# Experts, overflow turns and last stage in one block, with the sample tile in float32 on four column quarters

**Profile.** The page is one execution under the profiler, slowest core; times in us unless marked ns, Lnnn a source line. Parts: engine busy times, 40 slices in busy tenths (PEclk is TensorE's granted clock), DMA queues, the critical chain, the costliest instruction groups (busy, mean ns, idle before and its releaser), DMA issues. The chain is left out here.

```text
span 1366.5 us, 18490 instructions
## 1 busy us (share of the span) xinstructions
PE 1291.0 (94%) x6698; PEld 951.6 (70%) x6698; DVE 866.5 (63%) x787; ACT 779.8 (57%) x887; POOL 201.5 (15%) x207
## 2 busy tenths in 40 slices
PE   7999999999999999888999999999999999964998
PEld 3777666764665566556877777788777778843886
DVE  5444411223455677464888888888888888846554
ACT  5434311123555567445877787778777877735453
POOL 3000100000000000011222222222222222200000
PEclk9999999999999999999999999999999999986999
DMA  8767557461120011395799999999999999813552
GB/s 298 271 224 244 210 198 229 130 216 47 47 88 30 23 47 47 155 362 225 318 368 372 370 385 388 388 377 370 374 368 370 372 385 379 356 60 127 207 207 109
DMA packets 63866, 332.66 MB, mean 243 GB/s; under 512 B 12543, under 2 KB 12831, under 8 KB 49838
## 3 DMA queue, kind: packets, MB, share of 16 engines
q1 hardware_dynamic: 45374, 281.29, 53.3%
q0 software_dynamic: 18432, 50.56, 10.1%
HBM read 309.08 MB, written 39.74 MB: 255 GB/s over the span
## 5 line engine op out<-in xcount | busy, mean ns | idle before, releaser
L1354 DVE TENSOR_TENSOR w_lo<-w_gate,w_hi 128x2048 fp32r<-128x2048 f32 x64 | 146.5, 2292 | 32.7 <-ACT w_hi L1350 32.7
L1354 DVE TENSOR_TENSOR w_lo<-w_down,w_hi 128x2048 fp32r<-128x2048 f32 x64 | 146.3, 2286 | 12.5 <-ACT w_hi L1350 12.5
L1152 DVE TENSOR_TENSOR_SCAN keep<-keep 128x512 f32<-128x512 f32 (+3 forms) x96 | 88.6, 964 | 88.2 <-ACT beta L1079 88.2
L1354 DVE TENSOR_TENSOR w_lo<-w_up,w_hi 128x2048 fp32r<-128x2048 f32 x64 | 143.5, 2284 | 0.0
L1350 ACT ACTIVATE w_hi<-w_down 128x2048 fp32r<-128x2048 f32 x64 | 122.4, 1913 | 0.0
L1350 ACT ACTIVATE w_hi<-w_up 128x2048 fp32r<-128x2048 f32 x64 | 122.2, 1911 | 0.0
L1350 ACT ACTIVATE w_hi<-w_gate 128x2048 fp32r<-128x2048 f32 x62 | 118.4, 1911 | 0.0
L1365 PE MATMUL p_g<-w_hi,xeT_hi 128*128 128x512 f32 x256 | 104.1, 407 | 2.5 <-DVE xeT_lo L1573 2.5
L1365 PE MATMUL p_y<-w_hi,hiddenT_hi 128*128 128x512 f32 x256 | 104.0, 406 | 2.1 <-DVE hiddenT_lo L1599 2.1
L425 PE MATMUL p_z<-w_in_hi,xT_hi 128*128 128x512 f32 x256 | 105.6, 412 | 0.0
L1365 PE MATMUL p_u<-w_hi,xeT_hi 128*128 128x512 f32 x256 | 102.7, 401 | 0.0
(11 more groups left out here) (267 smaller groups left out, 2542.2 us busy)
## 6 DMA issues: line engine op xcount, KB each, us to landing
w_gate<-in_w_experts SPq DMA_DIRECT2D x32, 2048.0 KB, 12.9
w_up<-in_w_experts SPq DMA_DIRECT2D x32, 2048.0 KB, 15.7
w_down<-in_w_experts SPq DMA_DIRECT2D x32, 2048.0 KB, 8.1
v_sb<-in_cache_kT SPq DMA_DIRECT2D x64, 256.0 KB, 6.7
w_in_raw<-in_cache_v SPq DMA_DIRECT2D x64, 256.0 KB, 4.1
xT_raw<-in_xT_all POOLq DMA_DIRECT2D x16, 512.0 KB, 5.3
y_loaded<-expert_rows SPq DMA_DIRECT2D x8, 1024.0 KB, 6.9
x_res<-in_x_all POOLq DMA_DIRECT2D x9, 512.0 KB, 5.4
```

What stands on the lines that cost most here:

```text
L1152: ins = dve.tensor_tensor_scan(out=row, data0=row, data1=row, initial=first, op0=ALU.mult, op1=ALU.bypass)
L1354: dve.tensor_tensor(out=w_lo[slot][:], in0=chunk_of(c, par), in1=w_hi[slot][:], op=ALU.subtract).then_inc(lo_ready, 1)
```

**Old kernel.**

| what | value |
|---|---|
| three runs | 1370.26, 1370.70, 1371.39 us; median 1370.7 |
| the profiled execution | 1368.36 us, its span 1366.5 |
| PE busy | 1291.0 us (94%) |
| PEld busy | 951.6 us (70%) |
| DVE busy | 866.5 us (63%) |
| ACT busy | 779.8 us (57%) |
| POOL busy | 201.5 us (15%) |
| HBM traffic | 255 GB/s over the span |
| mean granted clock of PE | 0.974 of full |

**Computes.**

```
h = h + mixed @ w_out;   m = rmsnorm(h, g_ffn)
h = h + sum over the row's two experts e of gate * (silu(m @ w_gate[e]) * (m @ w_up[e])) @ w_down[e]
gate = sigmoid(rmsnorm(h, g_ple) @ w_ple_gate)      # 1024 x 1024
h = h + gate * (p @ w_ple_proj)                     # p: rows x 256, w_ple_proj: 256 x 1024
```

**Modification.** The overflow turns and the last stage move into the experts' block, as functions that each engine calls behind its experts. Both block ends between them go, and the buffers of the last stage are laid out one by one over experts' buffers, with waits for the last use of each. Four of the nine tiles of p times `w_ple_proj` (5 to 8) leave the routing block; SP loads their `p` and `w_ple_proj` again late in the experts, ACT and DVE split them, PE multiplies them behind expert 31, ACT copies them into SBUF (`pp_end`) instead of DRAM. The sample tile's gate product is made in another form: its 32 first columns (8 used) times `g_ple`, in float32, by the raw weights, on four column quarters of PE, whose sums a product with `ple_sum4` adds up. PE waits for the sigmoid instead of DVE's multiplication. The last stage is written out without a loop. `...` marks what is left out.

```diff
+PP0 = 5
+PT0 = (PP0 - 1) * P
+PT1 = SEQ - PT0
...
-                for T in range(4, T_ALL):          # routing block: PE's pp_product, ACT's pp_copy
+                for T in range(4, PP0):
...
+        p_nt = pb(p5, "p_nt", 2 * CHUNK)
+        p_pp = pb(p5, "p_pp", 2 * CHUNK)
+        p_qr = [pb(p5, "p_quarters0"), None]
+        p_gt = pb(p5, "p_gt", 2 * CHUNK)
+        p_qr[1] = pb(p5, "p_quarters1")
+        x_smp = sb(p5, "samples_times_g", [P, KD, 32])
...
             @block.sync                            # experts' block, behind L1423
+                sp.wait_ge(lo_ready, place_of(last, 3) + 1)
+                sp.dma_start(wp2_raw[:].rearrange("p k n -> p (k n)"), A["w_ple_proj"]).then_inc(s_wp, 16)
+                sp.wait_ge(chunk_used, UP_LAST + RING)
+                sp.dma_start(pT2_raw[:].rearrange("p k n -> p (k n)"), A["p_T1"]).then_inc(s_pt, 16)
+                over_sp(sp)
+                ple_sp(sp)
...
+                over_pool(pool)                    # behind the two waits for the scatters
+                pool.sem_inc(y_stored, 1)
...
+                over_pe(pe)
+                ple_pe(pe)
...
                     if last:                       # ACT, expert 31 (DVE has the two low parts)
+                        act.wait_ge(s_wp, 32)
+                        act.activation(wp2_hi[:], wp2_raw[:], ACT.Copy).then_inc(p_hi, 1)
+                        act.wait_ge(s_pt, 32)
+                        act.activation(pT2_hi[:], pT2_raw[:], ACT.Copy).then_inc(p_hi, 1)
                         copy_y(e, par, None)
...
+        def ple_pe(pe):
...
+            pe.wait_ge(p_lo, 4)
+            for T in range(PP0, T_ALL):
+                pp_product(T)                      # from tile 6 on waits for ACT's copy of the tile before
+            transposes(0, 0)
+            pe.wait_ge(y_a, E_ALL)
+            def samples():
+                pe.wait_ge(xs_ready, 1)
+                pe.wait_ge(s_ple, 32)
+                for n in range(2):
+                    for r in range(2):
+                        for q in range(4):
+                            k = 4 * r + q
+                            ins = pe.matmul(p_qr[n][32 * q:32 * q + 32, :], x_smp[:, k, :], weight(n, k)[0], start=(r == 0), stop=(r == 1))
+                    ins.then_inc(q_done, 1)
+                transposes(1, 1)
+                pe.wait_ge(pp_copied, T_ALL)
+                pe.wait_ge(y0_zero, 4)
+                for n in range(2):
+                    cs = slice(n * CHUNK, (n + 1) * CHUNK)
+                    pe.wait_ge(q_copied, n + 1)
+                    pe.matmul(p_gt0[:, cs], ple_sum4[:], q_sb[:, cs], start=True, stop=True).then_inc(gt_done, 1)
...
+                    if T > 1:
+                        pe.wait_ge(sg_ready, T * 2 - 1 + n)
...
+            split_hi(0, range(3))                  # ACT, ple_act
+            pp_copy(5)
+            split_hi(0, range(3, 6))
+            pp_copy(6)
+            split_hi(0, range(6, KD))
+            split_hi(1, range(1))
+            pp_copy(7)
+            split_hi(1, range(1, 3))
+            stats(0, 0)
+            pp_copy(8)
+            split_hi(1, range(3, KD))
+            for n in range(2):
+                cs = slice(n * CHUNK, (n + 1) * CHUNK)
+                act.wait_ge(q_done, n + 1)
+                act.activation(q_sb[:, cs], p_qr[n][:], ACT.Copy).then_inc(q_copied, 1)
...
+            split_lo(0, range(KD))                 # DVE, ple_dve, behind the two memsets
+            dve.wait_ge(chunk_used, ALL_CHUNKS + RING)
+            dve.memset(ple_sum4[:], 0.0).then_inc(y0_zero, 1)
...
+            combine(0, 0, 1)
+            split_lo(1, range(3))
+            norm(0, 0)                             # tile 0: x_smp from p_nt times g_ple, no low part
+            split_lo(1, range(3, KD))
```

More of the change, by code:

```diff
@@ L914, in _ @@
                     sp.dma_start(m_dram.rearrange("(t p) n -> p t n", p=P)[:, :, D:MW], h_rs_rows[:]).then_inc(s_rs, 16)
-                for T in range(T_ALL):
+                for T in range(PP0):
                     sp.wait_ge(pp_copied, T + 1)
@@ L1132, in _ @@
                     act.activation(w_hi[c][:], w_g[0][:, KC * c:KC * c + KC, :], ACT.Copy).then_inc(hi_ready, 1)
-                for T in range(4, T_ALL):
+                for T in range(4, PP0):
                     pp_copy(T)
@@ L1315, in build @@
         w_lo = [sb(p4, f"w_lo{i}", [P, KC, CHUNK], F32R) for i in range(RING)]
-        x_hi = [sb(p4, f"xeT_hi{i}", [P, KD, P], F32R) for i in range(2)]
-        x_lo = [sb(p4, f"xeT_lo{i}", [P, KD, P], F32R) for i in range(2)]
+        x_hi, x_lo = [], []
+        for i in range(2):
+            x_hi.append(sb(p4, f"xeT_hi{i}", [P, KD, P], F32R))
+            x_lo.append(sb(p4, f"xeT_lo{i}", [P, KD, P], F32R))
         act_g = sb(p4, "silu_gate", [P, F])
@@ new lines, in build @@
+        p5 = ExitStack()
+        assert nc.sbuf_base == at_ple
+        over_wp = ExitStack()
+        o5 = [sb(over_wp, f"out{i}", [P, D]) for i in range(2)]
+        over_wp.close()
+        wp2_hi = sb(p5, "w_ple_proj_hi2", [P, PLE // P, D], F32R)
+        over_raw = ExitStack()
+        wp2_raw = sb(over_raw, "w_ple_proj2", [P, PLE // P, D])
+        over_raw.close()
+        wp2_lo = sb(p5, "w_ple_proj_lo2", [P, PLE // P, D], F32R)
+        wg_hi = [sb(p5, f"w_ple_gate_hi{n}", [P, KD, CHUNK], F32R) for n in range(2)]
@@ new lines, in build @@
+        pp_end = sb(p5, "ple_parts", [P, T_ALL - PP0, D])
+        pp = [sb(p5, f"ple_part{i}", [P, D]) for i in range(2)]
+        pT2_hi = sb(p5, "pT_hi2", [P, PLE // P, PT1], F32R)
+        over_raw = ExitStack()
+        pT2_raw = sb(over_raw, "pT_raw2", [P, PLE // P, PT1])
+        over_raw.close()
+        pT2_lo = sb(p5, "pT_lo2", [P, PLE // P, PT1], F32R)
+        sg = sb(p5, "sigmoid_gate", [P, D])
+        junk5 = sb(p5, "squares_of_h2", [P, D], BF16)
+        st5 = [sb(p5, f"stats5_{i}", [P, 4]) for i in range(2)]
@@ new lines, in build, with weight, loads, turns @@
+        s_o = [sem("out_stored0"), sem("out_stored1")]
+        def weight(n, k):
+            return (w_g, w_u)[n][0][:, k, :], wg_hi[n][:, k, :], wg_lo[n][:, k, :], g_ple_c[:, k:k + 1]
+        def loads(T, i, par):
+            return T // 2 + 1 if i is None else (i + 1 if par else i + 2)
+        def turns(eng, body, ahead=None):
+            n = eng.value_load(over[0:1, 0:1], min_val=0, max_val=N_OVER)
+            with eng.If(n > 0):
+                if ahead:
+                    ahead()
+                with eng.Fori(0, n) as v:
+                    body(v)
@@ new lines, in over_sp, with ahead, body @@
+        def over_sp(sp):
+            def ahead():
+                sp.wait_ge(chunk_used, ALL_CHUNKS + RING)
+                sp.wait_ge(y_a, E_ALL)
+                sp.wait_ge(p_lo, 4)
+                for i in range(2):
+                    sp.wait_ge(s_ys[i], 16 * (E_ALL // 2))
+                sp.dma_start(o_c3[:], A["c_route"]).then_inc(v_c, 16)
+                sp.wait_ge(v_set, 2)
+            def body(v):
+                sp.wait_ge(v_pool, v * POOL_STEPS + 1)
+                e = sp.value_load(over[0:1, bass.ds(v + 1, 1)], min_val=0, max_val=E_ALL - 1)
+                load_part(sp, bass.ds(e, 1), 0, w_g[1], v_w)
+                load_part(sp, bass.ds(e, 1), 1, w_u[1], v_w)
+                load_part(sp, bass.ds(e, 1), 2, w_d[1], v_w)
+            turns(sp, body, ahead)
```

682 lines of the change are left out of this document (338 added, 344 removed).

**Predicted.** PE was taken to set the pace in the experts, with idle gaps before and behind them. Gains of 5.8 + 15.2 + 2.0 = 23.0 took 1368.36 to 1345.4 profiled, 1347.7 median; range of 8 in 10: 1338.5 to 1357.

**Effect.** Faster: a run takes 1.6% less time than it did.

| | before | after |
|---|---|---|
| median of the runs beside each other | 1371.05 us (4 runs, 1370.26 to 1372.85) | 1350.28 us (4 runs, 1345.15 to 1352.40) |
| profiled execution, its span | 1368.36, 1366.5 us | 1345.15, 1343.3 us |
| granted clock, mean | 0.974 | 0.986 |

The ratio is 0.9841, 95% interval 0.9820 to 0.9862: 20.8 us faster. Forecast were 1347.7 for the median and 1345.4 for the profiled execution.

The account below looks back on a forecast made before the run.

Parts of the forecast that it names:

- What bounds the kernel: PE sets the pace in the experts, which stay unchanged; the gain lies in PE's idle gaps before and behind them.
- Part 1, 5.8 us: End of routing block: without four products it ends with POOL's drain, 7.0 us earlier, less 1.2 for low clock.
- Part 2, product 5 behind `p_y`: Behind the experts: count and 3.7 us jump pass behind running products, so product 5 starts at 1220.3, old time scale.
- B: Rival behind the experts: count read or jump fetched only once PE runs dry; 4.4 us later, 1352.1; chance 0.12.
- Part 2, the products: Gap behind the experts: products 5 to 8 each wait for ACT's copy, the last ending at 1235.0, old time scale.
- rival A: Clock already low in the gap, products 6 to 8 taking 5.1 us each; 6.1 later, 1353.8; chance 0.17.
- Part 2, the sample tile: Behind product 8: 16 products on column quarters cost 2.1 us and the two sums 0.9.
- Part 2, the clock in tile 1: After PE idles from 1238.7 to 1243.9: transposes 0.9 us slower, 5.8 us of tile 1 at half rate, losing 2.7.
- Part 3, 2.0 us: Last stage: PE waits for the sigmoid, not DVE's product, saving 0.33 us in each of six tiles; bounds 0 and 2.6.
- Sum: Whole kernel: 5.8 + 15.2 + 2.0 = 23.0 us faster, part 4 counting 0.

Follow-up runs that it names:

- three blocks: The changed kernel with the two block ends put back, so that experts, overflow turns and last stage are separate blocks: 1365.1 us, ratio 0.9949.
- part 1 alone: The kernel before with products, copies and stores of tiles 5 to 8 dropped from the routing block, nothing in their place: 1365.09 us, ratio 0.9948.
- the wait for the bank: The changed kernel with PE waiting again for DVE's gated product instead of the sigmoid, for tiles 2 to 8: 1353.42 us, ratio 0.9855.
- the 64 bytes put right: The changed kernel with 64 bytes more ahead of `w_hi2` and of the last stage's transposed tiles, making addresses modulo 128 equal: 1347.3 us, ratio 0.9834.
- tile 5 back: The changed kernel with tile 5's part moved back into the routing block, leaving three late products: 1349.3 us, ratio 0.9834.

**Why the prediction was right.**

- **What bounds the kernel**: right. The experts' stretch is the same within 1.4 us, and nearly all of the difference is in the two gaps.
- **Part 1, 5.8 us**: right in mechanism and size. POOL's drain ends the block and the transposes come 7.0 us sooner; 1.4 go again on the way to the last `p_y` group, where 1.2 were charged for the low clock. That stretch took 592.5 to 593.6 us in the profiles of the kernel before and its variants, so the 1.4 are hardly told from chance. That nothing changes the drain was luck: it took 6.79 to 9.12 us over all profiles, and the way from table products to experts 10.3 to 12.6 (mean 11.5, which would make 6.0 of the 7.0) in the seven profiles with four late products.
- **Part 2, product 5 behind `p_y`**: right in time. It starts 0.9 us behind the group, as soon as PE can. The count is read under running products, so B's "only when PE has run dry" is false. Its other half, a dear jump that nothing covers, was not tested: the prediction carried the 3.7 us over, and the jump takes 0.37 in the new program. Those 3.3 us would have gone in three blocks too, as part 1 alone shows. That a dear jump would have been covered is not shown.
- **Part 2, the products**: each next one 1.5 or 1.1 us behind the last, the full clock kept; rival A is false for these waits. They end at 1228.4; the forecast 1235.0 is 1227.8 when its time scale is moved by the 7.2 us between the two last `p_y` groups.
- **Part 2, the sample tile**: mis-sized twice. I read eight rows in 1.07 and in 3.70 us as eight products of the program; they are four, for each float32 product has two rows. So 16 quarters are 32 rows in 3.65 us, not 2.1, and two sums four rows in 1.88 at the full clock, not 0.9. The first error cost nothing, as PE waits for tile 1's h anyway. The second stood on the path but was covered in part by the split of tile 1 on ACT and DVE.
- **Part 2, the clock in tile 1**: the step "about 5.8 us of tile 1 run at half rate, which loses 2.7" failed. DVE's fifth low part (1234.2, forecast 1234.1 on this scale) and tile 1's combine (1236.8, forecast 1236.7) came when they were due. But PE's wait for it was 3.1 us, not 5.2, because the quarters took longer. The clock fell for 3.4 us only (1237.6 to 1241.0), most of it under the sums, and 0.4 us of tile 1, which cost some 0.5 us there instead of 2.7. Tile 1 starts 27.6 us behind the end of the last `p_y` group; 28 were forecast.
- **Part 3, 2.0 us**: the mechanism was right, 1.3 us by the experiment, but the sum left out a term. The new places of the transposed tiles widen the spacing by 5.8 ns, 2.2 us over the stage, and tile 2's h comes 0.7 to 1.2 us late in tile 1. Stores 11.9 us apart, not 11.7.
- **Sum**: in the profiled pair 7.0 - 1.4 + 18.2 - 2.3, and 1.7 from the untouched first stretch, make 23.2, with 23.0 forecast. In the last stretch the 2.7 for a low clock didn't come, but part 3 came out 4.3 worse than its 2.0, together 1.6 worse than forecast; the 1.7 of the first stretch are chance. So the total is closer than its terms. The medians differ by 20.8, since the profiled run lies 5.1 us below its median after and 2.7 before.

**What to carry to other kernels.**

Merging blocks gives back what the engines wait for around the block ends, most of all when work that needs nothing from the stage before can stand first in PE's queue: here 13 us of 21. Look at the jumps too: the same one cost 3.6 us in one program and 0.4 in another, and such a difference is easily booked on the edit. When a change moves tensors, check the spacing of single matmuls before and after, as a place in SBUF can take back what a removed wait gives. Behind a merge look at once for the next wait in the written order of the engines; moving one combine ahead of five splits gave more than the whole of part 3.

**What the runs showed of the hardware.**

- A shift of the stationary factor by 64 bytes changes the spacing of 128x512 matmuls from 227.8 to 233.3 ns, the banks change nothing (227.7).
- A drain of GpSimd takes 5.116 us behind the experts' last scatter in all 14 profiles, though the queue has waited for the landing of the scatters before it, so the scatters don't explain its length; what it waits for stays open. Behind the two gathers of the routing block it takes 6.79 to 9.12 us.
- PE's jump over the same body took 3.4 to 3.7 us in the four profiles of one program and its copies with other places, and 0.35 to 0.37 in the ten others.
- Behind waits of PE of 3.1 us in the same place the clock fell in four profiles (the changed kernel's two, the wait for the bank, the 64 bytes put right) and not in two (three blocks, tile 5 back); behind waits of 1.1 us between bursts of 2.8 us it stayed at 1.00.
- A float32 matmul of 512 columns shows as two rows: 0.46 us each with 128 columns of the stationary factor, 0.11 with 32 (four quarters at a time).
- The stages ahead of the change differ by 8 us from profile to profile of nearly the same program.
